# Three projections in flight for branch B's keys and queries, and the shared key rotated in four pieces

## The diff under test

The rotation of the shared key and its sum of squares are cut into four pieces of four tiles, which VectorE does within the latents' stage. The tables CB and SB are made ahead of it; the tables CQB and SQB move from the head of the keys' stage to its key 0.4. In the keys' and the queries' stage the first 512 columns of a projection rotate over three banks, and the rest (values, or the queries' rotary part) goes to banks of its own with a signal of its own, issued after the transposes. The root of tile t is made one step later, after the square of tile t+1; transposes come three steps after the projection. The fillers of the queries' stage use another bank.

```diff
-        def latent_stage(st, cqT, ckvT, krope):
+        def latent_stage(st, cqT, ckvT, krope, krss, CB, SB, kr_a, kr_b):
...
+            def dve_key_rotary(i0, i1):
+
+                dve.wait_ge(cx_rs.s, i1)
+                dve.wait_ge(tb_own.s, tb_own.b)
+                k, a, b = krope[:, i0:i1, :], kr_a[:, i0:i1, :], kr_b[:, i0:i1, :]
+                C, S_ = CB[:, i0:i1, :], SB[:, i0:i1, :]
+                n1 = dv_inc(dve.tensor_tensor(out=a, in0=k, in1=k, op=ALU.mult))
+                dve.tensor_tensor(out=b[:, :, 0:16], in0=k[:, :, 16:32], in1=S_[:, :, 0:16], op=ALU.mult)
+                n2 = dv_inc(dve.tensor_tensor(out=b[:, :, 16:32], in0=k[:, :, 0:16], in1=S_[:, :, 16:32], op=ALU.mult))
+                dve.wait_ge(dv.s, n1)
+                n1 = dv_inc(dve.tensor_reduce(out=krss[:, i0:i1], in_=a, axis=AX.X, op=ALU.add))
+                dve.wait_ge(dv.s, n1)
+                n3 = dv_inc(dve.tensor_tensor(out=k, in0=k, in1=C, op=ALU.mult))
+                dve.tensor_scalar(out=krss[:, i0:i1], in0=krss[:, i0:i1], scalar1=1.0 / 96, scalar2=EPS, op0=ALU.mult, op1=ALU.add).then_inc(kr_ss.s, 1)
+                dve.wait_ge(dv.s, n3)
+                dve.tensor_tensor(out=k, in0=k, in1=b, op=ALU.add).then_inc(kr_rot.s, 1)
...
+                    if t in (7, 11, 15):
+                        dve_key_rotary(t - 7, t - 3)
+                    if t == 17:
+                        dve_key_rotary(12, 16)
...
+        def key_banks(t):
+            return banks[(t + 2) % 3], banks[3]
+
+        def query_banks(t):
+            return banks[t % 3], banks[3 + 3 * (t % 2)][:, 0:256]
+
+        def latent_keys_begin(srcT, w, keys_of, waits):
 
             def pe_begin():
                 for t in range(2):
                     yield keys_of[t]
                     for s_, v_ in waits[t]:
                         pe.wait_ge(s_, v_)
-                    pe_mm(X_[t][:, 0, :], lambda kc: srcT[:, kc, t * 128:(t + 1) * 128], lambda kc: w[:, kc, 0:512], kch)
-                    pe_mm(X_[t][:, 1, 0:NW], lambda kc: srcT[:, kc, t * 128:(t + 1) * 128], lambda kc: w[:, kc, 512:512 + NW], kch).then_inc(bh_x.s, 1)
+                    pe_mm(key_banks(t)[0], lambda kc: srcT[:, kc, t * 128:(t + 1) * 128], lambda kc: w[:, kc, 0:512], 2).then_inc(bh_x.s, 1)
+                    if t == 0:
+                        pe_mm(key_banks(t)[1], lambda kc: srcT[:, kc, t * 128:(t + 1) * 128], lambda kc: w[:, kc, 512:1024], 2).then_inc(bh_vx.s, 1)
 
             return {"pe": pe_begin()}, lambda: None
...
+            NX_ = 3
+            NH = 3
+            X_ = key_banks if keys else query_banks
+            hb = ring(st, "bhhb", [128, 8, 96], BF16, NH)
...
-            LT = NB_
+            lo = {k: k.b for k in (bh_x, bh_vx, bh_sq, bh_ss, bh_rs, bh_raw, bh_free, bh_v, bh_rot, bh_tr, bh_outa, bh_outv)}
+            LT = 3
             L = NT + LT + 1
...
             def pe_latent_heads():
                 for t in range(L):
-                    if t < NT:
-                        if t >= NB_:
-                            pe.wait_ge(bh_free.s, lo[bh_free] + t - NB_ + 1)
-                            if keys:
-                                pe.wait_ge(bh_v.s, lo[bh_v] + t - 1)
-                        if t >= NB_:
-                            pe_mm(X_[t % NB_][:, 0, :], lambda kc: srcT[:, kc, t * 128:(t + 1) * 128], lambda kc: w[:, kc, 0:512], kch)
-                            pe_mm(X_[t % NB_][:, 1, 0:NW], lambda kc: srcT[:, kc, t * 128:(t + 1) * 128], lambda kc: w[:, kc, 512:512 + NW], kch).then_inc(bh_x.s, 1)
+                    if 2 <= t < NT:
+                        nope, rope = X_(t)
+                        if t >= NX_:
+                            pe.wait_ge(bh_free.s, lo[bh_free] + t - NX_ + 1)
+                        pe_mm(nope, lambda kc: srcT[:, kc, t * 128:(t + 1) * 128], lambda kc: w[:, kc, 0:512], kch).then_inc(bh_x.s, 1)
                     u = t - LT
                     if 0 <= u < NT:
                         pe.wait_ge(bh_free.s, lo[bh_free] + u + 1)
@@ -1618,59 +1658,74 @@
                             else:
                                 pe.wait_ge(bh_outv.s, lo[bh_outv] + u - k)
                         for h in range(8):
-                            inst = pe.matmul(pairs[2][0:96, h // 4, (h % 4) * 128:(h % 4 + 1) * 128], lhsT=hb[u % NB_][:, h, :], rhs=identb[:, :], start=True, stop=True)
+                            inst = pe.matmul(pairs[2][0:96, h // 4, (h % 4) * 128:(h % 4 + 1) * 128], lhsT=hb[u % NH][:, h, :], rhs=identb[:, :], start=True, stop=True)
                         inst.then_inc(bh_tr.s, 1)
+                    if 1 <= t < NT:
+                        if keys:
+                            pe.wait_ge(bh_v.s, lo[bh_v] + t)
+                        elif t >= 2:
+                            pe.wait_ge(bh_raw.s, lo[bh_raw] + t - 1)
+                        pe_mm(X_(t)[1], lambda kc: srcT[:, kc, t * 128:(t + 1) * 128], lambda kc: w[:, kc, 512:1024 if keys else 768], kch).then_inc(bh_vx.s, 1)
                     yield (t + 1) / L
 
             def act_latent_heads():
...
                 for t in range(L):
                     if t < NT:
-                        X = X_[t % NB_]
+                        nope, rope = X_(t)
                         act.wait_ge(bh_x.s, lo[bh_x] + t + 1)
                         if t >= 2:
                             act.wait_ge(bh_ss.s, lo[bh_ss] + t - 1)
-                        if not keys:
-                            act.activation(out=sq[t % 2][:, :, 64:96], in_=X[:, 1, 0:256].rearrange("p (h d) -> p h d", h=8), func=AF.Square)
-                        act.activation(out=sq[t % 2][:, :, 0:64], in_=X[:, 0, :].rearrange("p (h d) -> p h d", h=8), func=AF.Square).then_inc(bh_sq.s, 1)
+                        inst = act.activation(out=sq[t % 2][:, :, 0:64], in_=nope.rearrange("p (h d) -> p h d", h=8), func=AF.Square)
                         if keys:
-                            act.activation(out=vals[:, t, :, :].rearrange("p b (e d) -> p b e d", e=3)[:, :, 0:3:2, :], in_=X[:, 1, :].rearrange("p (b e d) -> p b e d", b=4, e=2), func=AF.Copy).then_inc(bh_v.s, 1)
+                            inst.then_inc(bh_sq.s, 1)
+                    v = t - 1
+                    if 0 <= v < NT:
+                        if keys:
+                            act.wait_ge(kr_ss.s, v // 4 + 1)
+                        act.wait_ge(bh_ss.s, lo[bh_ss] + v + 1)
+                        if v >= 2:
+                            act.wait_ge(bh_free.s, lo[bh_free] + v - 1)
+                        n = ac_inc(act.activation(out=rs[v % 2][:], in_=ss[v % 2][:], func=AF.Ln, bias=krss[:, v:v + 1] if keys else epst[:], scale=1.0 / 96))
+                        act.wait_ge(ac.s, n)
+                        act.activation(out=rs[v % 2][:], in_=rs[v % 2][:], func=AF.Exp, scale=-0.5).then_inc(bh_rs.s, 1)
+                    if not keys and t < NT:
+                        act.wait_ge(bh_vx.s, lo[bh_vx] + t + 1)
+                        act.activation(out=sq[t % 2][:, :, 64:96], in_=rope.rearrange("p (h d) -> p h d", h=8), func=AF.Square).then_inc(bh_sq.s, 1)
+                    if keys and t < NT:
+                        act.wait_ge(bh_vx.s, lo[bh_vx] + t + 1)
+                        act.activation(out=vals[:, t, :, :].rearrange("p b (e d) -> p b e d", e=3)[:, :, 0:3:2, :], in_=rope.rearrange("p (b e d) -> p b e d", b=4, e=2), func=AF.Copy).then_inc(bh_v.s, 1)
                     u = t - LT
...
+            def dve_sum(t):
+                dve.wait_ge(bh_sq.s, lo[bh_sq] + t + 1)
+                dve.tensor_reduce(out=ss[t % 2][:], in_=sq[t % 2][:], axis=AX.X, op=ALU.add).then_inc(bh_ss.s, 1)
 
             def dve_latent_heads():
                 for t in range(L):
+                    if keys and t < NT:
+                        dve_sum(t)
                     v = t - 1
                     if 0 <= v < NT:
-                        X = X_[v % NB_]
-                        f = rs[v % NB_][:].unsqueeze(2)
+                        nope, rope = X_(v)
+                        f = rs[v % 2][:].unsqueeze(2)
                         dve.wait_ge(bh_rs.s, lo[bh_rs] + v + 1)
-                        if v >= NB_:
-                            dve.wait_ge(bh_tr.s, lo[bh_tr] + v - NB_ + 1)
+                        if v >= NH:
+                            dve.wait_ge(bh_tr.s, lo[bh_tr] + v - NH + 1)
                         if keys:
-                            if v == 0:
-                                dve.wait_ge(kr_rot.s, 1)
-                            dve.tensor_tensor(out=hb[v % NB_][:, :, 64:96], in0=krg[:, v, :].unsqueeze(1).to_broadcast([128, 8, 32]), in1=f.to_broadcast([128, 8, 32]), op=ALU.mult)
+                            dve.wait_ge(kr_rot.s, v // 4 + 1)
+                            dve.tensor_tensor(out=hb[v % NH][:, :, 64:96], in0=krg[:, v, :].unsqueeze(1).to_broadcast([128, 8, 32]), in1=f.to_broadcast([128, 8, 32]), op=ALU.mult)
                         else:
                             if v >= 2:
```

(62 more changed lines are left out.)

## What the kernel has to compute

```python
h = rms_norm(x, g_norm)
proj = h @ w_in                      # split: ..., c_q (384), c_kv (256), k_rope (32), ...
q_b  = (rms_norm(c_q, g_cq) @ w_uq).reshape(b, s, 8, 96)
kv_b = (rms_norm(c_kv, g_ckv) @ w_ukv).reshape(b, s, 8, 64 + 64)
k_nope, v_b = kv_b[..., :64], kv_b[..., 64:]
k_b = concatenate([k_nope, broadcast(k_rope over the 8 heads)], -1)      # 96 wide
q_b, k_b = rms_norm(q_b, g_qn_b), rms_norm(k_b, g_kn_b)
q_b[..., 64:], k_b[..., 64:] = rotate(...), rotate(...)                  # 32 rotary columns
o_b = causal_attention(q_b, k_b, v_b)
```

## Where the time went without the edit

| | |
|---|---|
| measured time, median of 3 | 1293.57 us |
| span of the profiled execution, slowest core | 1291.5 us |
| busy share, TensorE / VectorE / ScalarE / GpSimd | 84% / 69% / 68% / 27% |
| latents, 639.38 to 690.0 us | TensorE busy 46.18 of 50.62 us, VectorE 29.15, granted clock 0.90 |
| head of the keys' stage, 690 to 711 us | TensorE busy 11.93 of 21.00 us, granted clock 0.68 |
| rest of the keys' stage, 711 to 769.5 us | TensorE busy 50.27 of 58.50 us, ScalarE 39.48, VectorE 34.62 |
| queries' stage, 769.5 to 836.8 us | TensorE busy 48.81 of 67.30 us, VectorE 39.25, ScalarE 36.98, GpSimd 36.46 |

### Its profile

One profiled execution on the slowest core, in us unless ns is written; L12 is line 12 of the kernel. 1 busy time (PEld: TensorE's weight loads), 2 busy tenths in 40 slices (PEclk: granted clock), 3 DMA queues, 4 the chain that ended last, 5 costly groups with the idle time before them and its releaser, 6 DMA issues.

```text
span 1291.5 us, 23045 instructions; the slowest of 8 cores (1284.2 to 1291.5 us)
## 1 busy us (share of the span) xinstructions
PE 1087.3 (84%) x6504; PEld 480.0 (37%) x6504; DVE 896.7 (69%) x1336; ACT 873.0 (68%) x1405; POOL 346.6 (27%) x623
## 2 busy tenths in 40 slices
PE   2878888999983978889895987678999868998999
PEld 1442333444431532222263434333434423333434
DVE  5768888999995657677566646449855556777634
ACT  4658887999992668899763755587998694333300
POOL 3343442344345660000136335400000201213200
PEclk9889998999996988999897989999999999999999
DMA  8413230225449320000044631220000404566866
GB/s 229 148 35 83 66 83 1 83 66 145 139 125 192 76 54 1 1 1 2 13 96 122 166 116 42 72 117 1 1 1 2 131 1 125 165 192 178 248 216 230
DMA packets 158089, 121.53 MB, mean 94 GB/s; under 512 B 36496, under 2 KB 131856, under 8 KB 157712
## 3 DMA queue, kind: packets, MB, share of 16 engines
q1 hardware_dynamic: 141552, 90.18, 26.4%
q10 hardware_dynamic: 16416, 29.89, 6.9%
HBM read 87.34 MB, written 28.31 MB: 90 GB/s over the span
## 4 chain that ended last, share of the span: by engine, by line
PE 61%; ACT 12%; DVE 11%; issue 10%; POOL 1%; DMA 1%; ACTq 1%; SPq 1%; PEldq 1%; DVEq 0%; PEld 0%; POOLq 0%
PE bank L325 40%; PE bank L1045 7%; ACT sb_pT L978 5%; PE bank L1059 3%; PE bank L1068 3%; DVE sb_keep L1274 2%; PE bank L1237 2%; PE bank L1223 2%; PE bank L1070 2%; ACT sb_rec L981 1%; DVE sb_macc L2113 1%; PE bank L717 1%; ACT sb_keep L1257 1%; DVE sb_bhss L1673 1%; DVE sb_et L1012 1%
## 5 line engine op out<-in xcount | busy, mean ns | idle before, releaser
L978 ACT ACTIVATE sb_pT<-bank 128x1024 bf16<-128x1024 f32 (+1 forms) x336 | 285.8, 911 | 32.3 <-PE bank L1045 17.9
L325 PE MATMUL bank<-sb_wb,sb_hT 128*128 128x512 bf16 (+3 forms) x1024 | 200.5, 353 | 32.7 <-SPq L80 15.1
L1375 DVE TENSOR_SCALAR_CACHE_REDUCE sb_keep<-sb_irow,sb_bmid 128x384 bf16<-128x384 f32 (+2 forms) x144 | 169.8, 1245 | 4.5 <-POOL sb_bmid L1338 2.9
L325 PEld LDWEIGHTS bank<-sb_wb,sb_hT 128*128 128x128 bf16 x1024 | 94.7, 102 | 123.7 <-issue 49.6
L989 DVE TENSOR_TENSOR sb_pT<-sb_pT,sb_maskT 128x1024 bf16<-128x1024 bf16 (+3 forms) x160 | 97.0, 626 | 46.6 <-ACT sb_pT L978 45.8
L325 PE MATMUL bank<-sb_yT,sb_wbn 128*128 128x512 bf16 x384 | 93.2, 378 | 11.0 <-DVE sb_macc L2110 7.7
L1045 PE MATMUL bank<-sb_qbT,sb_kbT 96*128 96x512 bf16 (+3 forms) x320 | 87.2, 354 | 15.9 <-ACT sb_pT L978 12.4
L274 POOL TENSOR_TENSOR sb_wg<-sb_stg,sb_gk 128x1024 bf16<-128x1024 f32 x9 | 17.5, 1946 | 291.6 <-DMA sb_stg<-w_in 180.0
L274 POOL TENSOR_TENSOR sb_wb<-sb_stg,sb_gk 128x1024 bf16<-128x1024 f32 (+1 forms) x42 | 78.8, 1882 | 62.2 <-DMA sb_stg<-w_in 40.6
L1257 ACT ACTIVATE sb_keep<-bank 128x1024 bf16<-128x1024 f32 (+3 forms) x86 | 76.8, 917 | 22.4 <-PE bank L1223 21.1
L1059 PE MATMUL bank<-sb_pT,sb_vbu 128*128 128x512 bf16 (+3 forms) x320 | 86.1, 352 | 2.1 <-DVE sb_et L1010 2.0
(11 more groups left out here) (260 smaller groups left out, 2071.9 us busy)
## 6 DMA issues: line engine op xcount, KB each, us to landing
sb_stg<-w_in SPq DMA_DIRECT2D x57, 512.0 KB, 5.4
sb_keep<-x SPq DMA_DIRECT2D x16, 512.0 KB, 6.1
ga<-sb_maskT SPq DMA_DIRECT2D x32, 256.0 KB, 2.7
out<-sb_oo ACTq DMA_DIRECT2D x32, 256.0 KB, 4.3
sb_hg<-ga ACTq DMA_DIRECT2D x29, 256.0 KB, 3.9
sb_hr<-gb ACTq DMA_DIRECT2D x25, 256.0 KB, 3.9
sb_stg<-w_br SPq DMA_DIRECT2D x24, 256.0 KB, 4.1
sb_wb<-x SPq DMA_DIRECT2D x17, 256.0 KB, 6.8
```

The costliest lines, as they stand in the source:

```text
L325: inst = pe.matmul(ps_ap, lhsT=lhs_of(kc), rhs=rhs_of(kc), start=(kc == 0), stop=(kc == kch - 1))
L978: act.activation(out=pT[n % NP][:, :, lo:hi], in_=pairs[n % 2][:, :, lo:hi], func=AF.Exp, scale=float(scale)).then_inc(at_p.s, 1)
L1375: dve.tensor_scalar(out=jv[r][:, 0:(i + 1) * 128], in0=row(i), scalar1=mid[:, c:c + 1], scalar2=0.0, op0=ALU.is_ge, op1=ALU.add, accum_out ...
```

## A guess before measuring

The prediction took TensorE as the busiest engine of all three stages, each engine working in order. Gains of 2 + 1.5 + 4 less 0.5 made 7 us, reaching the end: 1286.6 us, range 1279.5 to 1293.0 us.

## Measured

Slower: a run takes 1.6% more time than it did.

The changed kernel took 1315.03 us (median of 4 runs, 1314.30 to 1315.31), the kernel before 1293.39 us in the same comparison (1291.72 to 1293.78, 4 runs). The ratio is 1.0164, with a 95% interval of 1.0135 to 1.0193. Some executions fall into a slower state, in which the cores of a die show a lower clock, and every measured time and ratio here is of the others.

A forecast was written before the change was run, and what follows sets the result against it.

The forecast's parts named there:

- the head of the keys' stage: Start of the keys' stage: about 4.4 of TensorE's 8.41 us wait go, the memory's weights then hold it; 2 us gained.
- The rest of the keys' stage: Keys' stage after its head, 8.2 us idle on TensorE: three tiles in flight should return about 1.5 us.
- The queries' stage: 18.5 us idle: projection-to-freed-bank loop need not close in two tiles; barrier and single transpose buffer stay; 4 us gained.
- The latents: Latents' stage: the pieces of the rotation cost about 0.5 us at its tail.
- The other side named in the prediction: Later root and separate second half cost 32 tiles 0.1 us each, latents 2 us: about 1298.8 us; slower had chance 0.12.

## Afterwards

### Why the prediction was wrong

**The main cause is the later root.** ScalarE makes the root of tile t only after the square of tile t+1, so VectorE's multiplication of tile t waits for the next tile's projection, and everything behind it in VectorE's stream, the evacuation of a transpose last of all, waits too. In the changed kernel VectorE waited 23.9 us for roots in the queries' stage (4.6 us before) and TensorE 15.6 us for VectorE's evacuations (4.5 us before). With the root alone put back, the changed kernel took 1307.32 us instead of 1315.03 and its queries' stage 63.2 us instead of 72.9; the kernel before with the later root alone took 1312.87 us instead of 1292.58.

It is the largest cause, not the only one. With the woven-in fillers (the projections of merge gates) and the memory's projections alone at their old steps the changed kernel took 1310.73 us, with the rotation alone in one piece 1310.87 us. With root, fillers, memory and rotation all put back it took 1296.36 us. What is left, the third bank, the split projections and the transposes a step later, gained nothing: that kernel is 3.8 us slower than the one before, and no run parts these three.

**Where it was right.** The prediction gave the head of the keys' stage 2 us: the rotation leaves the first wait, but the memory's weights, loaded behind the barrier, then hold TensorE, with one more tile done by that point. The first wait did shrink (8.41 to 2.05 us), and TensorE did then wait for the weights (3.47 us). The memory's projection started 0.9 us earlier in the stage on the slowest cores (0.6 us in the medians of the 8), with the next tile's projection, 1.03 us of matmuls, now done ahead of it. So these 2 us were about right. When the fillers and the memory were put at their old steps, the wait for the weights was 8.5 us (core 4), as long as the one that had been removed.

**The rest of the keys' stage, predicted 1.5 us shorter.** The whole stage was 10.5 us longer (80.4 to 90.9 us). The prediction expected the gain from three tiles in flight, and took the weave as unchanged. But the stage had become 20 steps long, and five fillers' copies slipped behind the next tile's work on ScalarE, 7.8 us of TensorE's waits. At their old steps those waits were gone, the keys' stage took 86.1 us and the kernel 1310.73 us.

**The queries' stage, predicted 4 us shorter.** It was 8.8 us longer. This is the step that failed most. The prediction reasoned that the loop from projection to freed bank no longer had to close within two tiles, and overlooked that the bank was not what the stage waited for: 6.1 us of TensorE's waits before were a filler's evacuation and about 1 us a freed bank. The later root then made the order within ScalarE's and VectorE's streams worse. With the root back and three banks kept, the stage took 63.2 us with the fillers at their new steps and 68.9 us at their old ones, against 64.1 us before at the old ones. So the gain of 0.9 us is not shown to be the third bank's: in the new places the fillers' copies held TensorE for 3.5 us, in the old ones for 6.1 to 7.7.

**The latents, predicted 0.5 us longer, measured 4.0 us.** That the pieces cost something was right; where they cost, and how much, was not. The prediction looked for the cost at the tail only. But a piece also delays VectorE's copies of the transposed latents, for which there is one pair of banks, so TensorE's next transposes wait within the stage. The timeline of the changed kernel around the second piece:

```profile
672.35 1.90 POOL L274 TENSOR_TENSOR sb_qbT<-sb_stg,sb_gk 128x1024 bf16<-128x1024 f32 x1 [0.73 <-DMA sb_stg<-w_in]
672.42 1.98 DVE L1505 TENSOR_TENSOR sb_yT<-sb_yT 128x128 f32<-128x128 f32 x1
...
676.72 0.44 PE L1525 MATMUL bank<-sb_identb,sb_cxrb 128*128 128x128 bf16 x5 [2.20 <-DVE sb_qbT L1562]
```

A multiplication that took 0.29 us in the third and fourth piece took 1.98 us here and ended within 0.15 us of GpSimd's 1.90 us multiplication, which had begun 0.07 us before it. The Trainium skill, page "SBUF — State Buffer", section "SBUF: two separate sides", says that a VectorE instruction with two SBUF inputs and a GpSimd instruction that reads SBUF take a shared port pair as an exclusive lock for a whole instruction, the later one waiting; the trace agrees. TensorE waited 8.7 us in five waits for these copies over the latents, against 4.3 us in three before (core 4). With the rotation in one piece that wait was 4.0 us, the latents took 47.2 us (50.9 in pieces) and the kernel 1310.87 us.

**The other side named in the prediction** was the later root and the separate second half, at 0.1 us a tile, and a latents' stage 2 us longer, 1298.8 us in all. It named the right parts at too low a price: keys and queries lost 19.3 us over 32 tiles, 0.6 us each, the shifted fillers' share included, and the latents 4.0 us. The later root is not passed on as one small delay a tile; VectorE's wait for it holds back every instruction behind it in that stream, and the next engine waits for the last of them.

### What to carry to other kernels

Before giving a stage more buffers, read which wait ends last there: if it is an evacuation or an order within a stream and not a freed buffer, a third buffer has little to win (here nothing that the runs show), and moving a producer (here the root) one tile later to use it adds a wait in front of everything that its consumer does. When a stage's number of steps changes, work woven in by shares of the stage changes its place between the steps; count the places again, stage by stage, as the new ones cost the keys' stage 4.8 us and, with the root in its own step, saved the queries' stage 5.7. Work moved out of a visible wait at a stage's head has to find slack at its new place, and a load that starts behind the same barrier may take over the wait.

### What the runs showed that was not expected

Waits of TensorE of the same length had different prices. In the keys' stage of the changed kernel it waited three times in a row for a filler's evacuation, with the same work between one and the next (core 4, TensorE):

```profile
731.64 3.35 PE L325 MATMUL bank<-sb_hT,sb_qbT 128*128 128x512 bf16 x8 [2.45 <-ACT sb_qbT L1806]
...
738.99 3.43 PE L325 MATMUL bank<-sb_hT,sb_qbT 128*128 128x512 bf16 x8 [2.47 <-ACT sb_qbT L1806]
...
746.20 1.89 PE L325 MATMUL bank<-sb_hT,sb_qbT 128*128 128x512 bf16 x8 [2.47 <-ACT sb_qbT L1806]
```

The granted clock of the last two stretches (TensorE by window, changed kernel):

```profile
738.99:742.26 3.27, 3.27 (x9) 0.52 0.81 196
746.20:747.90 1.70, 1.70 (x8) 1.00 0.47 11
```

After the first two waits the clock was close to the lower level, 1.2 GHz (0.54 and 0.52), and the 8 matmuls took 1.5 us longer than after the third, where it was the full 2.4 GHz. So a wait of 2.5 us can cost 4 us or 2.5; what decided between them stays open, as the second and the third came alike, after the same work and 7 us behind another such wait. In the queries' stage the granted clock was 0.88 in the changed kernel (core 4) and 0.95 before on the same core.

The parts did not add up within one stage either. In the queries' stage the old steps of the fillers gained 4.3 us with the later root (72.9 to 68.6), but with the root and the rotation back as well the stage took 68.9 us with the fillers at their old steps, and 63.2 us with the root alone back and the fillers at their new ones. The wait for the fillers' copies, 7.7 us against 3.5, and a granted clock of 0.87 against 0.96 (cores 6 and 4) go with that difference.
